# A two-block decoder kernel: block 2's first attention re-ordered around its exponentials, its differential heads combined on VectorE and transposed once, values in full fp32

**Trace summary.** One profiled execution on the slowest core, in us unless ns is written; L12 is line 12 of the kernel. 1 busy time (PEld: TensorE's weight loads), 2 busy tenths in 40 slices (PEclk: granted clock), 3 DMA queues, 4 the chain that ended last, 5 costly groups with the idle time before them and its releaser, 6 DMA issues.

```text
span 3988.4 us, 53598 instructions
## 1 busy us (share of the span) xinstructions
PE 3775.1 (95%) x19818; PEld 3123.0 (78%) x19818; DVE 2068.7 (52%) x3527; ACT 1516.2 (38%) x2325; POOL 245.0 (6%) x353
## 2 busy tenths in 40 slices
PE   7999988999999998899989889899999898999997
PEld 5788876887787887688768768788888687887886
DVE  4633456777763355677764454443233435754343
ACT  4233354332323334533244356432122335653222
POOL 0000000001000000000000053000000002410000
PEclk9999999999999999999999999999999999999999
DMA  3212222446322133144531102111111121112222
GB/s 120 95 64 74 95 96 69 143 145 201 110 95 68 59 106 106 53 143 142 189 119 59 43 2 40 42 53 60 63 66 62 35 80 35 29 43 74 95 95 73
DMA packets 112432, 333.18 MB, mean 84 GB/s; under 512 B 32664, under 2 KB 33432, under 8 KB 111640
## 3 DMA queue, kind: packets, MB, share of 16 engines
q1 hardware_dynamic: 73472, 264.18, 19.8%
q0 software_dynamic: 14400, 52.44, 4.0%
q10 hardware_dynamic: 24408, 14.51, 1.6%
HBM read 328.99 MB, written 6.00 MB: 84 GB/s over the span
## 4 chain that ended last, share of the span: by engine, by line
PE 83%; DVE 6%; ACT 6%; issue 1%; DVEq 1%; POOL 1%; DMA 1%; ACTq 0%; POOLq 0%; SPq 0%
PE PS L575 13%; PE PS L576 13%; PE PS L577 13%; PE PS L948 10%; PE PS L951 10%; PE PS L949 10%; PE PS L650 2%; PE PS L737 2%; PE PS L1079 1%; PE PS L1022 1%; PE PS L746 1%; PE PS L1103 1%; PE PS L1042 1%; ACT PB L1636 1%; ACT L1342 1%
## 5 line engine op out<-in xcount | busy, mean ns | idle before, releaser
L1875 DVE TENSOR_TENSOR WL<-RAW,WH 128x1024 fp32r<-128x1024 f32 x494 | 604.2, 1223 | 519.8 <-ACT WH L1306 513.5
L1306 ACT ACTIVATE WH<-RAW 128x1024 fp32r<-128x1024 f32 x494 | 521.4, 1056 | 672.5 <-PE PS L951 363.4
L575 PE MATMUL PS<-HHI,WH 128*128 128x512 f32 x1632 | 650.8, 399 | 23.8 <-DVE HLO L1912 16.3
L576 PE MATMUL PS<-HLO,WH 128*128 128x512 f32 x1632 | 641.4, 393 | 0.0
L577 PE MATMUL PS<-HHI,WL 128*128 128x512 f32 x1632 | 640.0, 392 | 0.0
L948 PE MATMUL PS<-H2HI,WH 128*128 128x512 f32 (+1 forms) x1336 | 470.5, 352 | 0.0
L949 PE MATMUL PS<-H2LO,WH 128*128 128x512 f32 (+1 forms) x1336 | 445.3, 349 | 0.0
L575 PEld LDWEIGHTS PS<-HHI,WH 128*128 128x128 f32 x1632 | 307.8, 189 | 106.5 <-issue 23.2
L951 PE MATMUL PS<-H2HI,WL 128*128 128x512 f32 (+1 forms) x1336 | 388.3, 351 | 0.0
L577 PEld LDWEIGHTS PS<-HHI,WL 128*128 128x128 f32 x1632 | 307.7, 189 | 68.7
L576 PEld LDWEIGHTS PS<-HLO,WH 128*128 128x128 f32 x1632 | 308.1, 189 | 62.9 <-issue 0.5
(11 more groups left out here) (368 smaller groups left out, 6232.0 us busy)
## 6 DMA issues: line engine op xcount, KB each, us to landing
RAW<-in_stream SPq DMA_DIRECT2D x494, 512.0 KB, 3.2
MODW<-in_modw POOLq DMA_DIRECT2D x96, 512.0 KB, 3.6
bias_rows<-in_rpb ACTq DMA_DIRECT2D x8, 476.2 KB, 6.3
MEM<-in_mem ACTq DMA_DIRECT2D x3, 1024.0 KB, 4.7
X<-in_x SPq DMA_DIRECT2D x1, 2048.0 KB, 9.1
CROW<-in_crow POOLq DMA_DIRECT2D x4, 512.0 KB, 4.8
out<-X SPq DMA_DIRECT2D x1, 2048.0 KB, 7.0
BIAS<-bias_rows ACTq DMA_DIRECT2D x8, 224.0 KB, 4.7
```

What stands on the lines that cost most here:

```text
L575: nc.tensor.matmul(out, WH[:, slot, b * P:(b + 1) * P], hi, start=start, stop=False)
L576: nc.tensor.matmul(out, WH[:, slot, b * P:(b + 1) * P], lo, start=False, stop=False)
L1306: A(WH[:, d, :], RAW[:, s, :], ACT.Copy).then_inc(high_split, 1)
L1875: TT(WL[:, d, :], RAW[:, s, :], WH[:, d, :].bitcast(F32), ALU.subtract).then_inc(split_ready, 1)
```

**Old kernel.**

| what | value |
|---|---|
| median of three runs | 3988.03 us |
| the profiled execution | 3990.18 us |
| its span, first to last instruction | 3988.4 us |
| TensorE matmul busy | 3775.1 us (95% of the span) |
| TensorE weight loads busy | 3123.0 us (78%) |
| VectorE / ScalarE / GpSimd busy | 2068.7 / 1516.2 / 245.0 us |
| mean granted TensorE clock | 0.982 of 2.4 GHz |
| share of the chain that ended last: TensorE, VectorE, ScalarE | 83%, 6%, 6% |

**Task.**

```python
def gqa_attend(q, k, v):
    s = jnp.einsum('bqkgd,bskd->bkgqs', q, k).astype(jnp.float32)
    p = jax.nn.softmax(s, axis=-1).astype(v.dtype)
    return jnp.einsum('bkgqs,bskd->bqkgd', p, v)

def diff_attend(q, k, v, lam):
    s = jnp.einsum('bqhjd,bshjd->bhjqs', q, k).astype(jnp.float32)
    p = jax.nn.softmax(s, axis=-1)
    a = (p[:, :, 0] - lam * p[:, :, 1]).astype(v.dtype)
    return jnp.einsum('bhqs,bshe->bqhe', a, v)
```

**Change tried.** Plain pairs: `norms` moves on TensorE behind the values, the wait for the former output leaves it, and ScalarE's copy of the spread reciprocals belongs to the pair before last. On ScalarE one of the two copies of the transposed probabilities stays ahead of the next pair's exponentials and the other moves behind them. On VectorE the output (L2380) moves from the end of an iteration to the head of a later one, ahead of the maxima.

Differential pairs: VectorE computes the ratio of the two sums times minus lambda, and adds the second probabilities times that ratio to the first in one pass over SBUF (`combine`, into `FULL_COMB`). TensorE then multiplies that one tile by one diagonal: 6 matmuls in place of 12 for a long pair. ScalarE copies the transposed tile out whole, behind the exponentials; VectorE's low part is gone; the values are one fp32 product per block in place of three fp32r ones, and the kept high and low parts of the values are gone. GpSimd makes one diagonal per differential pair.

```diff
-            parts = [((at + b * P) // T, at + b * P, h, b * P, h) for b in order for h in range(2)]
+            parts = [((at + b * P) // T, at + b * P, 0, b * P, None) for b in order]
...
+        def diagonals_of(k):
+            return 2 * min(k + 1, 24) + max(k - 23, 0)
...
             for k in range(FULL_PAIRS + 2):
                 if k < FULL_PAIRS:
-                    for h in range(2):
+                    if 2 <= k < 26:
+                        pool.wait_ge(full_spread, k - 1)
+                    if k >= 26:
+                        pool.wait_ge(full_turned, TURNED_FROM[k - 2][0] + 1)
+                    for h in range(2 if plain(k) else 1):
                         pool.wait_ge(full_inverse, 2 * k + h + 1)
...
-                    pe.wait_ge(full_exp if plain(u.k) else full_diag, 2 * u.k + 1 + max(p[2] for p in u.parts))
+                    if plain(u.k):
+                        pe.wait_ge(full_exp, 2 * u.k + 1 + max(p[2] for p in u.parts))
+                    else:
+                        pe.wait_ge(full_diag, diagonals_of(u.k))
+                        pe.wait_ge(full_combined, u.k - 23)
...
-                            last = nc.tensor.matmul(FLAT[:, at:at + P], FULL_P[u.k % 2][h][:, c:c + P], FULL_DIAG[:, u.k % 2, h, :],
-                                                    start=adds is None or adds == 0, stop=adds is None or adds == 1, skip_group_check=True)
+                            last = nc.tensor.matmul(FLAT[:, at:at + P], FULL_COMB[u.k % 2][:, c:c + P], FULL_DIAG[:, u.k % 2, 0, :],
+                                                    start=True, stop=True, skip_group_check=True)
...
-                        for x, (lv, rp) in enumerate(((vh, PTH), (vh, ptl), (vl, PTH))):
-                            last = nc.tensor.matmul(PS[:, 7, 0:2 * P], lv[:, kb * P:(kb + 1) * P], rp[:, units[0].par, b, :, :].rearrange("p q n -> p (q n)"),
-                                                    start=b == blocks[0] and x == 0, stop=b == blocks[-1] and x == 2)
+                        last = nc.tensor.matmul(PS[:, 7, 0:2 * P], U2[:, V_CHUNK[j], kb * P:(kb + 1) * P],
+                                                PTF[:, units[0].par, b, :, :].rearrange("p q n -> p (q n)"), start=b == blocks[0], stop=b == blocks[-1])
...
-                    if 1 <= k <= 24:
-                        norms(k - 1)
                     if 0 <= k < FULL_PAIRS and plain(k):
                         for n in TURNED_FROM[k]:
                             turned(n, TURNED[n].banks)
-                    if 24 < k <= FULL_PAIRS and len(TURNED[TURNED_FROM[k - 1][0]].banks) > 1:
+                    if 24 < k <= FULL_PAIRS:
                         n = TURNED_FROM[k - 1][0]
-                        turned(n, TURNED[n].banks[1:])
-                    if 24 <= k < FULL_PAIRS:
-                        n = TURNED_FROM[k][0]
-                        turned(n, TURNED[n].banks[:1])
+                        turned(n, TURNED[n].banks)
...
                     if 1 <= k <= 24:
                         values(k - 1, 0)
                         values(k - 1, 1)
+                        norms(k - 1)
...
-                    if 1 <= k <= 24:
-                        act.wait_ge(full_spread, k)
-                        A(FULL_NORM[:, (k - 1) % 2, :], PS[:, 7, 2 * P:3 * P], ACT.Copy).then_inc(full_norm, 1)
-                    if 0 <= k < FULL_PAIRS and plain(k):
-                        for n in TURNED_FROM[k]:
-                            if by_scalar(TURNED[n]):
-                                turned_high(n)
-                    if 24 < k <= FULL_PAIRS:
-                        turned_high(TURNED_FROM[k - 1][0])
+                    if 2 <= k <= 25:
+                        act.wait_ge(full_spread, k - 1)
+                        A(FULL_NORM[:, k % 2, :], PS[:, 7, 2 * P:3 * P], ACT.Copy).then_inc(full_norm, 1)
+                    halves = [n for n in TURNED_FROM[k] if by_scalar(TURNED[n])] if 0 <= k < 24 else []
+                    if halves:
+                        turned_high(halves[0])
                     if k + 1 < FULL_PAIRS:
                         exps(k + 1, 0)
                         exps(k + 1, 1)
...
+                    if halves:
+                        turned_high(halves[1])
+                    if 24 < k <= FULL_PAIRS:
+                        turned_high(TURNED_FROM[k - 1][0])
...
-                def inverse(k, h):
-
-                    dve.wait_ge(full_exp, 2 * k + h + 1)
-                    c = 4 + 2 * (k % 2) + h
-                    nc.vector.reciprocal(MX[:, c:c + 1], DEN[:, h:h + 1]).then_inc(full_inverse, 1)
+                def inverse(k):
+
+                    c = 4 + 2 * (k % 2)
+                    if k >= 2:
+                        dve.wait_ge(full_diag, diagonals_of(k - 2))
...
+                    dve.wait_ge(full_exp, 2 * k + 2)
+                    nc.vector.reciprocal(MX[:, c:c + 2], DEN[:, 0:2]).then_inc(full_inverse, 2)
+                    dve.drain()
+                    STT(MX[:, c + 1:c + 2], MX[:, c + 1:c + 2], LM[:, 4:5], DEN[:, 0:1], ALU.mult, ALU.mult)
+                    dve.drain()
+
+                def combine(k):
+
+                    c = 5 + 2 * (k % 2)
+                    if k >= 26:
+                        dve.wait_ge(full_turned, TURNED_FROM[k - 2][0] + 1)
+                    n = TA if all_keys(k) else TC
+                    STT(FULL_COMB[k % 2][:, 0:n], FULL_P[k % 2][1][:, 0:n], MX[:, c:c + 1], FULL_P[k % 2][0][:, 0:n], ALU.mult, ALU.add).then_inc(full_combined, 1)
...
                     dve.wait_ge(full_values, k + 1)
+                    dve.wait_ge(full_norm, k + 1)
...
+                for k in range(-1, FULL_PAIRS):
+                    if 2 <= k <= 25:
+                        output(k - 2)
+                    if k + 1 < FULL_PAIRS:
                         maximum(k + 1, 0)
                         maximum(k + 1, 1)
...
+                    if k >= 24:
+                        combine(k)
+                    for n in TURNED_FROM[k] if 0 <= k < 24 else ():
+                        if by_vector(TURNED[n]):
+                            turned_low(n)
+                    if k + 1 < FULL_PAIRS:
+                        inverse(k + 1)
```

More of the change, by code:

```diff
@@ L271, in build @@
         FULL_KH = kept_at("FULL_KH", (last_home,) * 4 + (tail + TA, u4 + TA, tail + TA, at_u2 + 10 * TA))
-        FULL_VH = kept_at("FULL_VH", (lo4 + 3 * TA,) * 4 + (tail + 2 * TA, last_home) * 2)
+        FULL_COMB = tuple(place(f"FULL_COMB{h}", [P, TA], at=at)[:] for h, at in enumerate((tail + 2 * TA, spare)))
         SUB_O = tuple(place(f"SUB_O{j}", [P, TA], at=lo4 + j * TA)[:] for j in range(4))
@@ L330, in by_vector @@
         def by_vector(u):
-            return not plain(u.k) or u.slots[1] - u.slots[0] == 2
+            return plain(u.k) and u.slots[1] - u.slots[0] == 2
         def scalar_count(n):
@@ L347, in build @@
         Q_CHUNK, K_CHUNK, V_CHUNK = (0, 1, 2, 3, 6, 7, 8, 9), (4,) * 4 + (10, 11, 12, 13), (5,) * 4 + (14, 15, 16, 17)
[L348 removed]
+        KEEPS = [("q", 0), ("k", 0), ("q", 1), ("q", 2), ("q", 3)] + [(x, j) for j in range(4, 8) for x in "qk"]
         KEEP_AT = {(6 * j + 1, "q"): ("q", j + 1) for j in range(7)}
[L350 removed]
+        KEEP_AT.update({(6 * j + 2, "k"): ("k", j + 1) for j in range(3, 7)})
         def keep_of(what, j):
[L353 to L354 removed]
+            held = {"q": FULL_QH, "k": FULL_KH}[what]
+            return held[j], {"q": Q_CHUNK, "k": K_CHUNK}[what][j]
         def kept_lows(what, j):
@@ L526, in _ @@
                 if k < FULL_PAIRS:
-                    for h in range(2):
+                    if 2 <= k < 26:
[3 more added lines that the diff above has]
+                    for h in range(2 if plain(k) else 1):
                         pool.wait_ge(full_inverse, 2 * k + h + 1)
                         r = MX[:, 4 + 2 * (k % 2) + h:5 + 2 * (k % 2) + h]
[L530 to L533, removed]
+                        nc.gpsimd.tensor_scalar(FULL_DIAG[:, k % 2, h, :], IDENT[:], r, None, ALU.mult).then_inc(full_diag, 1)
                 if k >= 2 and plain(k - 2):
                     full_output(k - 2)
-                for what in "qkv":
+                for what in "qk":
                     if (k - 1, what) in KEEP_AT:
@@ L1126, in values @@
                             taken_out(n)
-                        if k % FULL_QB == 0 and not plain(k):
-                            pe.wait_ge(full_kept_low, kept_lows("v", j))
                         if o:
                             pe.wait_ge(full_out, o)
-                        if plain(k):
-                            pe.wait_ge(full_norm, k + 1)
-                    ptl = SECOND["ptl"]
-                    vh, vl = FULL_VH[j], U2R[:, V_CHUNK[j], :]
                     half = len(blocks) // 2
@@ L1641, in turned_high @@
                     act.wait_ge(full_turned, n + 1)
-                    A(TURNED[n].into(PTF if plain(TURNED[n].k) else PTH), TURNED[n].source(), ACT.Copy).then_inc(full_high, 1)
```

(23 more changed lines are left out.)

20 lines of the change are left out of this document (9 added, 11 removed).

**After the run.** New time over old: 0.9932, so faster.

The changed kernel takes 3961.16 us (median of four runs, 3959.45 to 3965.52) beside 3988.55 for the kernel before (four runs): a ratio of 0.9932, 95% interval 0.9915 to 0.9949, 27.4 us less. A second measurement, beside the experiments, gave 0.9934 (0.9920 to 0.9948). The forecast was 21 us less, 3967.0 in a range of 3959 to 3980: the gain came out three tenths larger.

The account below looks back on a forecast made before the run. A loop of scores, maximum, exponentials and next scores, with ScalarE's copies in it, was taken to pace long pairs. Plain 10.4 plus differential 10.4 us, rounded to 21, took the median 3988.03 to 3967.0, range 3959 to 3980.

Parts of the forecast that it names:

- the two limits: Differential pairs: long ones meet the bare loop, 4.27 us; short ones are bound by TensorE, 3.4; four groups gain 10.8.
- drain: End of the stage, behind the last pair: counted 0.4 us longer, between -1 and +1.
- It stays as it is, since nothing leaves TensorE here: Full long plain pairs: TensorE's own work stays 4.60 us, so periods become 4.4, 4.6, 4.6.
- the short plain pairs stay: The two short plain pairs of a group, 6.81 us together, show no idle bracket at their end and stay.
- The norms: Plain pairs: moved behind the values, they let transposes and the first copy start 0.37 us earlier.
- The first group: First plain group, 37.8 us with GpSimd's stall: gains 4.0 us, 2.0 of hidden wait and some 2.0 in long pairs.
- I see nothing that takes this stall away: GpSimd's 8.34 us stall ahead of its first low part, in the first plain group, was expected to stay.
- The clock: Plain pairs: with less idle TensorE, half of some 2 us lost to a lowered clock returns, about 1.0 us.
- The first, output delaying maxima: Rival, chance 0.12: VectorE's output delays the maxima, long plain pairs go back towards 5.2 us, total 3973.6.
- The second: Rival, chance 0.06: `combine` and GpSimd get in each other's way, costing 5.6 us, total 3972.6.
- The clock ones: Rivals: one clock fall per group, 6 us, 3973 (0.08); half clock through the differential pairs, 4023 (0.04).
- The exclusion of VectorE and GpSimd: Rule against the change: with two SBUF inputs on VectorE, `combine` could wait a whole GpSimd low part; no run showed it.

Follow-up runs that it names:

- the copy alone: Kernel before with only ScalarE's second copy of plain pairs moved behind the exponentials: 3979.79 us, ratio 0.9990.
- the copy put back: Changed kernel with both ScalarE copies of plain pairs ahead of the exponentials again, norms still behind the values: 3966.10 us, ratio 0.9954.
- the run with the `tensor_scalar`: Changed kernel plus an early GpSimd instruction ahead of its loop, multiplying 128x8 numbers by a constant: 3954.97 us.
- that with the drains: Changed kernel plus three GpSimd drain instructions ahead of its loop, with no wait: 3958.49 us.
- the run with the copy ahead: Changed kernel with ScalarE's copy of the differential pairs ahead of the exponentials again: 3987.82 us, ratio 1.0007.
- the profile with the early subtraction: Changed kernel plus one GpSimd subtraction of 128x8 numbers, some 30 us ahead of the stage: 3960.57 us, ratio 0.9929.
- the run with two combinations: Changed kernel with the instruction of `combine` issued twice, a drain between: 3968.83 us, ratio 0.9956.

**Why the prediction was right, and where it was not.**

*Direction and mechanism.* The loop through scores, maxima, copies and exponentials set the long pairs, and taking copies out of it shortened them: the copy alone and the copy put back show it on both sides, 1.5 us and 1.3 us a clean plain group. The differential half went by the two limits as forecast: long pairs 4.25 to 4.28 (said 4.27), short ones 3.38 (said 3.4), the group 23.84 where 24.1 was said. Its gain is 11.33 where 10.4 was said, with a drain 0.29 longer where 0.4 was. Not tested apart were the fp32 values and the dropped kept parts.

*The step that failed* is "It stays as it is, since nothing leaves TensorE here", and with it that the short plain pairs stay. The 4.60 us taken as TensorE's own work in a full long pair, and the 6.81 of the short pairs, belonged to the old order. Besides, 5.21 - 0.61 counts the values at their full length of 1.53 us, while from start to start they took 1.46, up to the scores at 2375.49; the kernel before:

```profile
2374.03 1.53 PE L1140 MATMUL PS<-PTF,U 128*64 128x128 f32 x24
```

That makes 1.25 + 0.37 + 1.46 + 1.46 = 4.54. With the norms behind the values a pair's values take 1.36 us to the next instruction and not 1.46, the norms 0.32 and not 0.37: a full long pair is 4.39, and each short pair 0.15 less. A clean group gained 2.66 to 2.69 us, not 1.8; three, without the fallen clock of pair 13, gave 8.1, not 5.4.

*The norms* were given 0.37 us in the loop, rightly: with the copy moved and the norms left in place the loop stood at 4.72. The forecast did not see that this already mattered behind the copy, since it put TensorE's 4.6 in its way.

*The first group* gained 5.07 us (37.78 to 32.71) and, in the second profile of the changed kernel, 3.66, pair 2 having taken 6.20 us at a granted 0.68 in place of 4.39; said was 4.0. Of the ten profiles with this order of plain pairs, five show 4.39 and five 6.03 to 6.20, so the better of the two gains was luck. The stall stayed, as expected, but what was to be hidden behind it was not all hidden. The forecast let TensorE do pair 5's transposes and values while it waits, 2.0 us. The values wait too, for VectorE's former output, which stands behind GpSimd's late low part (2278.68 in the timeline of the stall). TensorE's waits, first in the kernel before, then the norms' in the changed one:

```profile
2289.76 0.44 PE L1114 MATMUL PS<-FULL_DIAG,ONES 128*64 128x128 f32 x4 [3.48 <-POOL FULL_DIAG L531]
```

```profile
2281.10 0.69 PE L1120 MATMUL PS<-FULL_DIAG,ONES 128*64 128x128 f32 x4 [0.24 <-POOL FULL_DIAG L537]
```

So 3.48 us became 2.01 and 0.24, and pair 5 went from 7.67 to 6.26: 1.4 gained, not 2.0. "I see nothing that takes this stall away" held for this change; with three more instructions it no longer shows.

*The clock* in the later plain groups is granted 1.00 from 2290 us on, and pair 13 takes 4.35: all of the 1.5 us lost there came back, where half was expected. 8.1 + 1.5 + 5.1 make the 14.65. That is one execution's clock: in the run with the `tensor_scalar` pair 7, and in that with the drains pair 13, took 5.56 us at a mean 0.69 in place of 4.35, so the new order does not rule such a fall out.

*The rivals.* The first, output delaying maxima, is there in one pair of a group, at 0.11 us. The second is not: no combination of the changed kernel took over 1.01 us. The clock ones did not come true with 1 us of idle TensorE in a pair; at 2.23 us, in the run with the copy ahead, the clock fell once a group. Idle time alone does not decide it: the 2.15 us ahead of pair 26 passed at 1.00 in the changed kernel, and in the profile with the early subtraction pair 26 took 5.02 us in place of 4.27.

*The exclusion of VectorE and GpSimd* is real here. In the changed kernel it falls elsewhere than feared; the timeline, VectorE then GpSimd:

```profile
2372.70 1.01 DVE L2377 SCALAR_TENSOR_TENSOR FULL_COMB<-FULL_P,MX,FULL_P 128x768 f32<-128x768 f32 x1
...
2374.05 1.35 DVE L2368 SCALAR_TENSOR_TENSOR MX<-MX,LM,DEN 128x1 f32<-128x1 f32 x1
...
2372.83 2.56 POOL L517 TENSOR_TENSOR U2R<-U,FULL_KH 128x768 fp32r<-128x768 f32 x1 [0.43 <-ACT FULL_KH L1625]
```

The combination was first, the low part took 2.56 us instead of 1.82, and the 128x1 multiply behind took 1.35 instead of 0.22, up to the low part's end. It lies in a short pair that TensorE bounds (3.38 like the others), so it cost nothing. The Trainium skill, page "SBUF — State Buffer", section "Who interferes with whom", has a VectorE instruction with two SBUF inputs and a GpSimd instruction that reads SBUF exclude each other, whoever starts first; this trace and the run with two combinations (2.34 us in place of 1.01) agree.

**What to carry to other kernels.**

Where a loop and an engine's own work lie within half a microsecond of each other, work out both for the new order, every instruction in its new neighbourhood, before taking the engine's figure from the old one as the floor. Undo one step at a time afterwards: here the copy's place or the halved transposes, taken back alone, lost the differential half's whole gain. And ask of an instruction moved next to a long operation of a neighbour engine which of the two comes first, since 1 us of delay was enough to turn a free collision into a paid one.

**What the runs showed of the hardware that was not expected.**

- A stall of 8.34 us in GpSimd's stream, in eight of eight profiles, with no releaser in the trace and no transfer near its end, that no longer shows with three more instructions ahead of the loop (five of five).
- A VectorE multiply of 128x1 held for 1.35 us in place of 0.22 beside a GpSimd subtraction of 128x768: so small an operand does not keep out of the collision.
- An idle time that feeds itself: 2.23 us without work, then a lower granted clock and transposes of 2.72 us in place of 1.60, and the next idle time is 2.23 us again.
- The same 24 value records are followed 1.36 us after their start by norms and 1.46 us after it by scores.
